# One ring of five groups for the expert weights, and a looped TensorE stream

**Trace summary.** How to read it: one execution, slowest core, us unless ns; L and a number is a source line. 1 busy time by engine, 2 the same in 40 slices (tenths; PEclk the granted TensorE clock), 3 DMA queues, 4 the chain that set the end, 5 groups by cost and what they waited for, 6 DMA issues and landing times.

```text
span 1297.5 us, 21249 instructions
## 1 busy us (share of the span) xinstructions
PE 1252.0 (96%) x8627; PEld 709.1 (55%) x8627; DVE 579.4 (45%) x1120; ACT 293.2 (23%) x524; POOL 14.2 (1%) x38
## 2 busy tenths in 40 slices
PE   9999999999999999999999999999999999999996
PEld 8999999999983343334433333333333333343332
DVE  5898999986955232322322222232222222232231
ACT  5444444445641010111101110011001010011011
POOL 1000000000000000000000000000000000000000
PEclk9999999999999999999999999999999999999999
DMA  9553453355799999999999999999999999999995
GB/s 356 196 189 136 165 182 139 139 187 207 266 407 423 427 430 429 433 429 431 430 429 432 429 432 432 432 431 431 433 429 432 433 432 431 430 433 425 427 429 223
DMA packets 29097, 467.47 MB, mean 360 GB/s; under 512 B 4442, under 2 KB 5386, under 8 KB 6652
## 3 DMA queue, kind: packets, MB, share of 16 engines
q1 hardware_dynamic: 29051, 466.82, 86.2%
HBM read 465.17 MB, written 1.64 MB: 360 GB/s over the span
## 4 chain that ended last, share of the span: by engine, by line
PE 66%; DMA 31%; DVE 2%; issue 0%; ACT 0%; DVEq 0%; SPq 0%; POOL 0%; POOLq 0%
PE pb L914 19%; PE pb L646 18%; PE pb L941 10%; DMA work<-in_w_gate_up 9%; DMA split_w<-in_w_gate_up 7%; DMA work<-in_w_down 4%; DMA late_w<-in_w_down 4%; DMA split_w<-in_w_down 4%; PE pb L971 3%; DMA late_w<-in_w_gate_up 2%; PE pb L864 2%; PE pb L807 2%; PE pb L587 1%; PE pb L733 1%; PE pb L735 1%; PE pb L734 1%
## 5 line engine op out<-in xcount | busy, mean ns | idle before, releaser
L1811 DVE TENSOR_SCALAR work<-pb 64x512 f32<-64x512 f32 x64 | 43.7, 683 | 522.0 <-PE pb L921 520.9
L914 PE MATMUL pb<-work,ubuf 128*64 128x512 f32 x1024 | 230.9, 604 | 14.2 <-DMA work<-in_w_gate_up 14.2
L646 PE MATMUL pb<-parts,whi 128*128 128x272 f32 (+1 forms) x1248 | 204.1, 285 | 0.0
L646 PEld LDWEIGHTS pb<-parts,whi 128*128 128x128 f32 x1248 | 172.4, 188 | 2.8 <-issue 2.8
L914 PEld LDWEIGHTS pb<-work,ubuf 128*64 128x64 f32 x1024 | 74.8, 139 | 158.2 <-issue 145.4
L1333 DVE TENSOR_TENSOR wlo<-work,whi 128x1024 fp32r<-128x1024 f32 x104 | 126.5, 1223 | 31.0 <-ACT whi L1074 30.2
L1074 ACT ACTIVATE whi<-work 128x1024 fp32r<-128x1024 f32 x104 | 109.9, 1061 | 107.2 <-PE pb L646 84.4
L914 PE MATMUL pb<-split_w,ubuf 128*64 128x512 f32 x544 | 119.9, 593 | 6.6 <-DMA split_w<-in_w_gate_up 6.6
L646 PE MATMUL pb<-parts,wlo 128*128 128x272 f32 (+1 forms) x624 | 126.1, 283 | 0.0
L941 PE MATMUL pb<-work,ubuf 128*64 128x512 f32 x544 | 123.6, 596 | 0.7 <-DMA work<-in_w_down 0.2
L914 PE MATMUL pb<-late_w,ubuf 128*64 128x512 f32 x480 | 107.5, 601 | 8.0 <-DMA late_w<-in_w_gate_up 8.0
(11 more groups left out here) (272 smaller groups left out, 1232.4 us busy)
## 6 DMA issues: line engine op xcount, KB each, us to landing
work<-in_w_gate_up SPq DMA_DIRECT2D x27, 4096.0 KB, 29.7
late_w<-in_w_gate_up SPq DMA_DIRECT2D x14, 4096.0 KB, 30.5
work<-in_w_down SPq DMA_DIRECT2D x13, 4096.0 KB, 29.0
split_w<-in_w_gate_up SPq DMA_DIRECT2D x13, 4096.0 KB, 30.8
work<-in_w_in SPq DMA_DIRECT2D x39, 1024.0 KB, 4.8
late_w<-in_w_down SPq DMA_DIRECT2D x6, 4096.0 KB, 27.3
split_w<-in_w_down SPq DMA_DIRECT2D x6, 4096.0 KB, 29.1
work<-in_w_gate_up SPq DMA_DIRECT2D x10, 2048.0 KB, 20.9
```

Of the source, the lines that this page charges most:

```text
L646: ins = pe.matmul(pb[:, bank + j, 0:TALL - t0], w[:, x, k * UNIT + j * P:k * UNIT + (j + 1) * P], of, start=first and w is whi and of is x ...
L914: ins = pe.matmul(pb[u * SLOTS:(u + 1) * SLOTS, bank, :], xT[:, 2 * i + k, :], w[:, k, u * HID:(u + 1) * HID], start=(i == 0 and k == 0), ...
L1811: dve.tensor_scalar(hg, pb[0:SLOTS, 4 + s, :], LIMIT, None, ALU.min).then_inc(min_rdy, 1)
```

**Timings so far.**

- measured time, median of 3 runs: 1299.83 us (1299.44 to 1300.48)
- span of the profiled execution: 1297.5 us
- PE busy: 1252.0 us (96%)
- DVE, ACT busy: 579.4 us, 293.2 us
- HBM read: 465.17 MB
- chain that ended last: PE 66%, DMA 31%, DVE 2%
- DMA issues of 4 MB for expert weights: 27 + 14 + 13 + 13 + 6 + 6 = 79

**Reference program.**

```python
h = h + token_mixer(rmsnorm(h, norm_mix_w), w_in, ..., w_conv_out, ..., w_ret_out, w_mix_out)
xt = rmsnorm(h, norm_ffn_w)
logits = xt @ w_router + b_router
top_v, top_i = lax.top_k(logits, 4)
gates = jax.nn.softmax(top_v, axis=-1)
def expert_block(args):               # the rows that chose expert e
    xb, e = args
    hgu = xb @ w_gate_up[e] + b_gate_up[e]          # 1024 x 2048
    h_gate, h_up = jnp.split(hgu, 2, axis=-1)
    h_gate = jnp.minimum(h_gate, 7.0)
    h_up = jnp.clip(h_up, -7.0, 7.0)
    act = h_gate * jax.nn.sigmoid(1.702 * h_gate) * (h_up + 1.0)
    return act @ w_down[e] + b_down[e]              # 1024 x 1024
out = rmsnorm(h + segment_sum(gates * expert rows), norm_final_w)[:, 16:]
```

**Change tried.** The tiles kept, cv and hw become a fifth group of the ring. Group i now goes to ring slot i % 5, and waits until group i-5 is used. Every group with i % 5 == 4 is loaded by four DMAs of 1 MB, as its places lie in three tiles. What is loaded there during the mixers is group 4 (block 1's first), not group 24. Pairs of 2 MB are used for groups 5 to 7 instead of 4 to 6. FIXED falls from 28 to 26, so that two more blocks use the later ring of 12 places. TensorE unrolls block 0 alone and loops five times over five blocks.

```diff
--- before.py
+++ after.py
@@ -42,8 +42,8 @@
 LOADS = 12
 AHEAD = 4
 PLACES = 16
-FIXED = 28
-KEPT = 24
+FIXED = 26
+GROUPS = 5
 HW = KC * UNIT // 2
 HS = 4
 BCOLS = NE * 3 * D // P
@@ -234,8 +234,7 @@
         begun, wmb_done = sem("begun"), sem("wmb_done")
         eid_in, par_in, bias_in, tab_in, rout_in, nwb_in = (sem(n) for n in ("eid_in", "par_in", "bias_in", "tab_in", "rout_in", "nwb_in"))
         landed = [sem(f"landed{s}") for s in range(6)]
-        e_in = [sem(f"e_in{s}") for s in range(PLACES // 4)]
-        kept_in = [sem(f"kept_in{i}") for i in range(4)]
+        e_in = [sem(f"e_in{s}") for s in range(GROUPS)]
         end_in = [sem(f"end_in{i}") for i in range(2)]
         l_in = [sem(f"l_in{s}") for s in range(LOADS // 2)]
         consts = sem("consts")
@@ -337,7 +336,11 @@
 
         def dmas_of(i):
 
-            return 4 if i in (2, 3) else 2 if i in (4, 5, 6) else 0 if i == KEPT else 1
+            return 4 if i in (2, 3) or i % GROUPS == 4 else 2 if i in (5, 6, 7) else 1
+
+        def part_at(i, part):
+
+            return kept_at(part) if i % GROUPS == 4 else place_at(4 * (i % GROUPS) + part)
 
         ROW2 = P // 2
 
@@ -363,32 +366,34 @@
                 b = (i - 1) // 3
                 of, q = ((w_dn, 0), (w_gu, 1), (w_gu, 0))[i % 3] if i else (w_gu, 0)
                 x = e + (b + 1 if i % 3 == 2 else b) if i else 0
-                sp.dma_start(place_at(4 * (i % 4), 4), expert_src(x, of, q)).then_inc(e_in[i % 4], 16)
+                g = i % GROUPS
+                if g < 4:
+                    sp.dma_start(place_at(4 * g, 4), expert_src(x, of, q)).then_inc(e_in[g], 16)
+                    return
+                for part in range(4):
+                    sp.dma_start(kept_at(part), expert_src(x, of, q)[:, part * 2 * D:(part + 1) * 2 * D]).then_inc(e_in[g], 16)
 
             def pair_of_four(i, e, half):
 
                 b = (i - 1) // 3
                 of, q = ((w_dn, 0), (w_gu, 1), (w_gu, 0))[i % 3]
                 x = e + (b + 1 if i % 3 == 2 else b)
-                sp.dma_start(place_at(4 * (i % 4) + 2 * half, 2),
-                             expert_src(x, of, q)[:, half * 4 * D:(half + 1) * 4 * D]).then_inc(e_in[i % 4], 16)
+                g = i % GROUPS
+                sp.dma_start(place_at(4 * g + 2 * half, 2),
+                             expert_src(x, of, q)[:, half * 4 * D:(half + 1) * 4 * D]).then_inc(e_in[g], 16)
 
             def one_of_four(i, e, part):
 
                 b = (i - 1) // 3
                 of, q = ((w_dn, 0), (w_gu, 1), (w_gu, 0))[i % 3]
                 x = e + (b + 1 if i % 3 == 2 else b)
-                sp.dma_start(place_at(4 * (i % 4) + part),
-                             expert_src(x, of, q)[:, part * 2 * D:(part + 1) * 2 * D]).then_inc(e_in[i % 4], 16)
+                g = i % GROUPS
+                sp.dma_start(part_at(i, part),
+                             expert_src(x, of, q)[:, part * 2 * D:(part + 1) * 2 * D]).then_inc(e_in[g], 16)
 
             def used(i):
 
                 return 4 * i + 4
-
-            def keep(part):
-
-                e = (KEPT - 1) // 3
-                sp.dma_start(kept_at(part), expert_src(e, w_dn, 0)[:, part * 2 * D:(part + 1) * 2 * D]).then_inc(kept_in[part], 16)
 
             def later_pair(n, e, of, i):
                 sp.dma_start(place_at(AHEAD + n, 2), expert_src(e, of, i // 4)[:, i % 4 * 2 * D:(i % 4 + 2) * 2 * D]).then_inc(l_in[n // 2], 16)
@@ -431,7 +436,7 @@
                 for c in range(2):
                     load(u + 4 + c, w_in, U_G + 2 * h + c)
                 if h in (1, 2):
-                    keep(h - 1)
+                    one_of_four(4, 0, h - 1)
             for g in range(UC):
                 load(GATE0 + 2 * g, w_in, U_GA + g)
                 load(GATE0 + 2 * g + 1, w_in, U_GB + g)
@@ -458,7 +463,7 @@
             sp.wait_ge(b_full, 48)
             sp.dma_start(wr, a["w_router"][0].rearrange("(k p) n -> p k n", p=P)).then_inc(rout_in, 16)
             sp.dma_start(brb, a["b_router"][0:1, :].to_broadcast([P, NE])).then_inc(rout_in, 16)
-            keep(2)
+            one_of_four(4, 0, 2)
 
             sp.wait_ge(merged, KC)
             four(1, 0)
@@ -471,27 +476,24 @@
                          .to_broadcast([P, D])).then_inc(nwb_in, 16)
 
             fours = 3 * FIXED + 1
-            unrolled = 32
-            trips = (fours - unrolled) // 12
-            for i in range(4, 7):
+            unrolled = 19
+            trips = (fours - unrolled) // 15
+            assert unrolled + 15 * trips == fours
+            for i in range(5, 8):
                 for half in range(2):
-                    sp.wait_ge(w_used, used(i - 4) - 2 + 2 * half)
+                    sp.wait_ge(w_used, used(i - GROUPS) - 2 + 2 * half)
                     pair_of_four(i, 0, half)
-                if i == 4:
+                if i == 5:
                     sp.wait_ge(gathered, 1)
                     sp.wait_ge(xr_rdy, 4)
-                    keep(3)
-            for i in range(7, unrolled):
-                if i != KEPT:
-                    sp.wait_ge(w_used, used(i - 8 if i - 4 == KEPT else i - 4))
-                    four(i, 0)
+                    one_of_four(4, 0, 3)
+            for i in range(8, unrolled):
+                sp.wait_ge(w_used, used(i - GROUPS))
+                four(i, 0)
             with sp.Fori(0, trips) as g:
-                for i in range(unrolled, unrolled + 12):
-                    sp.wait_ge(w_used, 4 * LOADS * g + used(i - 4))
-                    four(i, 4 * g)
-            for i in range(unrolled + 12 * trips, fours):
-                sp.wait_ge(w_used, used(i - 4))
-                four(i, 0)
+                for i in range(unrolled, unrolled + 15):
+                    sp.wait_ge(w_used, 5 * LOADS * g + used(i - GROUPS))
+                    four(i, 5 * g)
 
             sp.wait_ge(table_done, 4)
             rounds = sp.value_load(nblocks[0:1, 0:1], min_val=NE - 1 - FIXED, max_val=MAXB - 2 - FIXED)
@@ -869,12 +871,9 @@
 
                 def at(n):
                     i, part = 3 * j + 1 + n // 4, n % 4
-                    if i == KEPT:
-                        pe.wait_ge(kept_in[part], 16)
-                        return kept_at(part)
-                    count = sum(dmas_of(j) for j in range(i % 4, i + 1, 4))
-                    pe.wait_ge(e_in[i % 4], 48 * g + 16 * count)
-                    return place_at(4 * (i % 4) + part)
+                    count = sum(dmas_of(j) for j in range(i % GROUPS, i + 1, GROUPS))
+                    pe.wait_ge(e_in[i % GROUPS], (192 if i % GROUPS == 4 else 48) * g + 16 * count)
+                    return part_at(i, part)
                 return at
 
             def later_unit(i):
@@ -1021,11 +1020,10 @@
                 hidden(0, at, 4, b + 2, 2 * b + 2)
                 second_half(b, at, 8)
 
-            for j in range(8):
-                whole(j, fixed_unit(0, j), first=(j == 0))
-            with pe.Fori(0, FIXED // 4 - 2) as g:
-                for j in range(4):
-                    whole(4 * g + (8 + j), fixed_unit(g, 8 + j))
+            whole(0, fixed_unit(0, 0), first=True)
+            with pe.Fori(0, FIXED // 5) as g:
+                for j in range(1, 6):
+                    whole(5 * g + j, fixed_unit(g, j))
             add_residual()
             with pe.Fori(0, rounds) as i:
                 whole(i + FIXED, later_unit(i))
```

**After the run.** Slower: a run takes 0.63% more time than it did.

The changed kernel took 1307.49 us (1305.66 to 1309.43, 4 runs) against 1299.79 us for the kernel before (1299.44 to 1300.48): slower, at a ratio of 1.0063 with a 95% interval from 1.0051 to 1.0075. The profiled execution was its slowest run, 1309.43 us.

What follows compares the result with a forecast made beforehand. The prediction took DMA engines to bound the kernel from about 400 us to the last weights. Smaller DMAs added 3.2 us and 0.5 us, +3.7 us to 1303.5 us, taken as 1303.0 us, range 1299.0 to 1305.3 us.

Steps and rivals of the forecast that it cites:

- DMA bounds the kernel and that no bytes move: From about 400 us to the last weight's landing, DMA engines are full at 430 to 433 GB/s; bytes moved stay the same.
- One reading: At the kernel's end, the last weights land at 1279.5 us, with 18 us of unchanged tail work behind them.
- the deeper ring and earlier slack gain nothing: Fifth slot and TensorE's 10 us slack at block 1 instead of 7: no gain, as the DMA queue never runs dry.
- 14 groups in pieces of 1 MB cost 3.2 us: Groups 9, 14, ... 74 as four 1 MB DMAs: 9.94 us instead of 9.71 each, 3.2 us more in all.
- the six groups in pairs of 2 MB: Two more blocks' weights come in 2 MB pairs at 428.5 GB/s: 0.08 us more a group, 0.5 us in all.
- Taking 1303.0 us instead of the sum: Whole kernel: sum of +3.7 us gives 1303.5 us; 1303.0 us taken, as other small transfers may explain part of the lower rate.
- less unrolled TensorE code is off the path: In TensorE's code: less unrolling is off the path that bounds the time; no cost or gain counted.
- its rival that let the shorter code count: Queued DMAs keep their rate; only shorter code and early TensorE supply count: 1299.5 us; chance of within 0.2% 0.42.

**Why the prediction was wrong.**

The direction was right, the size was not: 1303.0 us was forecast, with 1305.3 us as the upper bound, and 1307.49 us was measured. The slowdown is made of two costs of about the same size, both in the DMA engines that bound the kernel from 400 us on. One is code that TensorE reads again in each trip of its new loop: 22 more packets of code in the kernel before cost 5.1 us (3.4 to 6.7 us). The other is 14 groups of weights in pieces of 1 MB: 5.1 us, scaled from 15 groups measured (3.6 to 6.7 us). Their sum is above the 8.2 us (6.6 to 9.7 us) that the ratio 1.0063 makes, but within these intervals. The prediction had only the second, and sized it too small.

**That DMA bounds the kernel and that no bytes move: right.** The weights are 466.82 MB before and after, the DMA share stays at 1.00 in the expert stage, and TensorE has gaps in both kernels. With TensorE's gather nearly left out of its loop the kernel before took 0.9996 of its time (0.9986 to 1.0007), so TensorE's work isn't the limit. One reading was off: 1279.5 us is the landing of the last weights that TensorE waited for. Two DMAs of 1 MB, issued at 1259.8 us, took a median of 23.2 us to land, so they came after it. Nothing waited for them.

**That the deeper ring and earlier slack gain nothing: right.** The kernel before, with its ring of four, unrolled TensorE code and 15 groups in 1 MB pieces, took 1307.86 us, 1.0073 of its old time (1.0060 to 1.0086). The changed kernel is at 1.0063 (1.0051 to 1.0075). The ring itself has no effect that these runs can tell from zero.

**That 14 groups in pieces of 1 MB cost 3.2 us: right in mechanism, sized too small.** With 15 groups in 1 MB pieces and nothing else changed, the kernel before took 1303.42 us, 0.42% more (0.30 to 0.55%), 5.5 us. For the 14 groups of the change that is 5.1 us (3.6 to 6.7 us), against the 3.2 us forecast for them. The packets show why: a row of 32 KB takes a median of 1215 ns, one of 8 KB 313 ns, so four short rows cost 1252 ns, 37 ns more, and each DMA engine carries 8 long rows of a group: 0.3 us a group, 4.1 us for 14. For the six groups in pairs of 2 MB the forecast had 0.5 us more. No run tests that term alone; the packets agree with it (two rows of 16 KB take 1226 ns, 11 ns more than one of 32 KB). Taking 1303.0 us instead of the sum, on the ground that the early 1 MB stretches carried other transfers, went the wrong way.

**That less unrolled TensorE code is off the path: wrong, and the step that failed.** The prediction put the code at nothing, and even its rival that let the shorter code count had it make the kernel faster. It took the shorter listing for less code read. Code is read while it runs, and a loop body is read again in each trip if it can't be kept. The old body of four blocks was kept: not one packet of code was read from 730 to 1090 us. The new body of five was not: 21 packets in the same stretch, 61 in all against 34. What this costs is shown from both sides. The kernel before with TensorE's loop unrolled, so that it reads 56 packets, took 1303.79 us, 0.39% more (0.26 to 0.52%), with every weight DMA as it was. The changed kernel with the loop body cut below the old one's length read 24 packets and fell from 1.0063 to 1.0019 of the kernel before, by 5.7 us, with its ring and its small DMAs in place. The same cut in the kernel before, whose loop read no code anyway, changed nothing (0.9996), so it isn't TensorE's missing work that made the difference.

**How code of 0.44 MB costs 5 us.** At 430 GB/s it is 1 us. But a packet of code is a piece of 16 KB on one DMA engine, about 1.06 us each by the trace, and a weight DMA is done when the last of its 16 engines is done. The engine that is behind sets the pace. The time between the first and the last engine's completion of a weight DMA grew by about 1.6 us in each trip of the new loop, up to 10.9 us, and stayed at 4.8 us before. In the kernel before with TensorE unrolled it reached 10.2 us. Shared evenly, the 27 more packets would have cost 27 x 1.06 / 16 = 1.8 us. Which engine got which packet isn't in the records, but they point to eight of the sixteen. In the kernel before with TensorE unrolled the times of the code packets repeat with a period of eight (1073, 1078, 1060, 1099, 1096, 1086, 1026, 1016 ns, then nearly the same again). For a weight DMA near its end (block 30's second pair), eight engines were done within 1.3 us, and the other eight 7.4 to 9.8 us after the first. And the time between first and last took a step of 1.6 us about every eight packets. By that, 22 more packets cost an estimated 22 x 1.6 / 8 = 4.4 us, against 5.1 us measured. It stays open why a step is 1.6 us where a packet takes 1.06 us.

The two costs can be added up for each run (an estimate): how much the time between the first and the last completion changed at that DMA, and 0.3 us (296 ns) for each group in 1 MB pieces. That is 4.4 us for 15 groups and 4.1 us for 14. The sum gives 5.0 us for the kernel before unrolled (5.1 measured), 5.6 us with small DMAs (5.5), 8.5 us with both (9.5), and with the pairs' 0.5 us 7.8 us for the change (8.2), 9.3 us for it unrolled (8.1) and 2.7 us for it with short code (2.5).

The Trainium skill, Runtime: NRT & Kernel Launch, section "Instruction fetch mechanics", says that code is refilled in blocks of 16 KiB, that TensorE holds 128 KiB, and that the cost of crossing a block is mostly hidden. The first agrees with the trace (0.34 MB in 21 packets). The last doesn't hold where DMA bounds the kernel: the measured 5 us decide. The Trainium skill, DMA: Bandwidth & Descriptors, section "Why a DMA increments its semaphore by 16 and not by 1", says that the engines finish independently and the semaphore counts them; the 16 completions that spread over 4.8 to 10.9 us agree.

**The stop at the jump back: not the cost.** TensorE stood for 2.8 and 2.3 us at two jump backs of the changed kernel. With its loop unrolled these stops were gone and it took 1308.14 us, 1.0062 of the kernel before (1.0046 to 1.0079), the same as with them; 5.1 us less would have been 1.0024.

**What to carry to other kernels.**

In a stage that DMA bounds, count the code as traffic: look at the packets of the instruction queue in the steady stretch, and size a loop body so that none are read there. A body one block longer, or an unrolled loop, cost about as much here as cutting 15 of 79 large transfers into quarters. When weights need a split place, cut it into as few and as long rows as the tiles allow, since short rows lower the rate even with the queue full.

**What was unexpected of the hardware.**

- A TensorE loop body of four expert blocks was kept over all its trips, and one of five was read again in every trip. The kernel before with TensorE unrolled read 17 packets of 16 KB in 360 us, 12.4 blocks of 29.1 us, so a block is about 22 KB of code: an estimate of 90 KB for the body that was kept and 112 KB for the one that wasn't. By the Trainium skill's 128 KiB (Runtime: NRT & Kernel Launch, section "Instruction fetch mechanics") both would fit; the trace says otherwise for the second. The later trips of the new loop read nine packets each, 147 KB, which is more than the body's estimate; what the rest is isn't shown.
- With 16 DMA engines all shown at a share of 1.00, they can still be 4.8 to 10.9 us apart in the same queue, and code seems to fall on half of them (argued from the completions and the packets' times, not recorded). The share tells nothing of that, and neither does the mean rate; only the completions do.
- Code reads cost more than their bytes: 22 more packets, 0.36 MB, cost 5.1 us (3.4 to 6.7 us).
